# The merge's output projection by seven quarter-size products per pair of token blocks

**Trace summary.** How to read it: one execution, slowest core, us unless ns; L and a number is a source line. 1 busy time by engine, 2 the same in 40 slices (tenths; PEclk the granted TensorE clock), 3 DMA queues, 4 the chain that set the end, 5 groups by cost and what they waited for, 6 DMA issues and landing times. The chain is left out here.

```text
span 2454.4 us, 45084 instructions
## 1 busy us (share of the span) xinstructions
PE 2343.6 (95%) x16926; PEld 2069.5 (84%) x16926; DVE 1587.7 (65%) x4065; ACT 1130.4 (46%) x2381; POOL 268.3 (11%) x461
## 2 busy tenths in 40 slices
PE   5999999999999999999999999969998899999998
PEld 2777788888999999999999967648888699999886
DVE  6867676554453766767555377758996877665665
ACT  4444444444422444444444376737776533331323
POOL 0000000000121110110000000233321011111000
PEclk8999999999999999999999999989999699999999
DMA  7232323333432322233322290975565655556442
GB/s 263 95 112 95 112 101 106 105 118 108 170 101 82 101 99 92 102 117 98 112 94 98 77 370 36 338 243 153 162 189 195 203 156 181 172 159 219 141 142 99
DMA packets 231864, 350.78 MB, mean 143 GB/s; under 512 B 47830, under 2 KB 167230, under 8 KB 226400
## 3 DMA queue, kind: packets, MB, share of 16 engines
q1 hardware_dynamic: 175232, 217.09, 28.4%
q0 software_dynamic: 34400, 119.40, 12.7%
q10 hardware_dynamic: 22016, 11.40, 1.6%
HBM read 240.45 MB, written 107.39 MB: 142 GB/s over the span
## 5 line engine op out<-in xcount | busy, mean ns | idle before, releaser
L304 PE MATMUL ps_f<-m_lo,w_hi 128*128 128x272 f32 (+1 forms) x2436 | 790.0, 324 | 12.7 <-DVE m_lo L614 6.1
L304 PE MATMUL ps_f<-m_hi,w_hi 128*128 128x272 f32 (+1 forms) x2436 | 794.0, 326 | 0.0
L304 PE MATMUL ps_f<-m_hi,w_lo 128*128 128x272 f32 (+1 forms) x2436 | 785.2, 322 | 0.0
L304 PEld LDWEIGHTS ps_f<-m_lo,w_hi 128*128 128x128 f32 x2436 | 459.1, 188 | 67.6 <-issue 32.3
L304 PEld LDWEIGHTS ps_f<-m_hi,w_lo 128*128 128x128 f32 x2436 | 459.9, 189 | 37.0
L304 PEld LDWEIGHTS ps_f<-m_hi,w_hi 128*128 128x128 f32 x2436 | 459.0, 188 | 33.8
L678 DVE TENSOR_TENSOR stage<-partial,ps_f 128x512 f32<-128x512 f32 (+2 forms) x348 | 171.3, 506 | 318.8 <-PE ps_f L304 307.3
L429 ACT ACTIVATE partial<-ps_f 128x272 f32<-128x272 f32 (+1 forms) x348 | 160.8, 462 | 392.6 <-PE ps_f L304 390.9
L391 ACT ACTIVATE w_hi<-w_raw 128x512 fp32r<-128x512 f32 x348 | 213.1, 625 | 204.1 <-PE ps_f L304 128.1
L585 DVE TENSOR_TENSOR w_lo<-w_raw,w_hi 128x512 fp32r<-128x512 f32 x348 | 238.9, 687 | 85.1 <-ACT w_hi L391 81.5
L703 DVE SCALAR_TENSOR_TENSOR conv<-stage,side,conv 128x1024 f32<-128x1024 f32 x108 | 138.4, 1281 | 8.1 <-ACT conv L445 6.8
(11 more groups left out here) (531 smaller groups left out, 4433.2 us busy)
## 6 DMA issues: line engine op xcount, KB each, us to landing
w_raw<-in_w_feat SPq DMA_DIRECT2D x58, 1024.0 KB, 5.9
gates<-scratch_g_d SPq DMA_DIRECT2D x56, 256.0 KB, 3.1
z_f<-scratch_z_d ACTq DMA_DIRECT2D x13, 768.0 KB, 4.7
scratch_conv_d<-conv POOLq DMA_DIRECT2D x18, 544.0 KB, 3.0
scratch_conv_d<-conv POOLq DMA_DIRECT2D x18, 512.0 KB, 2.9
kc<-in_k_cache SPq DMA_DIRECT2D x8, 1152.0 KB, 15.0
vc<-in_v_cache POOLq DMA_DIRECT2D x8, 1152.0 KB, 16.9
w_ada<-in_w_ada SPq DMA_DIRECT2D x8, 1024.0 KB, 14.9
```

The source lines that it names most:

```text
L304: last = pe.matmul(out[:, 0:n], l[:, cols], r, start=start and k == 0 and nth == 0, stop=k == KH - 1 and nth == 2, skip_group_check=not start)
```

**Timings so far.**

| what | before |
|---|---|
| median of three executions | 2463.05 us (2454.89 to 2463.8) |
| the profiled execution: its time | 2456.28 us |
| the profiled execution: its span | 2454.4 us |
| PE busy | 2343.6 us (95%) |
| DVE (VectorE) busy | 1587.7 us (65%) |
| ACT (ScalarE) busy | 1130.4 us (46%) |
| POOL (GpSimd) busy | 268.3 us (11%) |
| mean granted clock of TensorE | 0.979 of full speed |

**Task.**

```python
merged = jax.nn.sigmoid(proj[..., COL_GA:COL_GB]) * branch_a + jax.nn.sigmoid(proj[..., COL_GB:]) * branch_b
out = merged @ w_o
x_new = layer_norm(DEEPNORM_ALPHA * x + gate * out, ln_g, ln_b)
```

**Patch.** The token blocks are taken in pairs. The merged rows of a pair (256 tokens x 1024) and `w_o` (1024 x 1024) are each cut into two by two quarters, and the product is made by the scheme of Strassen and Winograd with seven products of quarter size (128 tokens x 512 depth x 512 columns) in place of eight. GpSimd makes four sums of row quarters per pair (`sums`); ScalarE and VectorE split all seven forms of the rows (`high`, `low`); under the last group of the merge VectorE makes four sums of weight quarters in each of four depth slices and seven forms of the weights are split (`low_weights`, `high_weights`). Four of the seven products add up in one PSUM bank (bank 0), and ScalarE copies what stands there before each further one (`keep`: `p1`, `u2`, `u3`); VectorE joins these copies with the products of the other three banks (`join`). The work of `rest` is regrouped by pairs (`gate_pair`, `centre`, `finish_pair`). The 64 sample tokens take five plain quarter products (`samples`, 60 matmuls), the second half of the columns with the form `s1` and `s4` of the weights. There are two sets of four PSUM banks. `m_raw` holds one pair, of which the last quarter is loaded later (`load_late`). The rows of `w_o` are loaded as two rows of 128 per depth slice.

```diff
--- before.py
+++ after.py
@@ -3140,6 +3140,10 @@
 W_AHEAD = 4
 HI_AHEAD = 2
 FIRST_AT = (0, 3)
+HALF_D = D // 2
+PARTS = ("11", "12", "s2", "s1", "s3", "s4", "22")
+GROUP = (("11", "12", "s4"), ("s3", "s1", "s2", "22"))
+S_AT = {"s3": 0, "s1": 1, "s2": 2, "s4": 3}
 
...
+        NPR, NFORM, SAMPLES = NBLK // 2, len(PARTS), NBLK // 2
+        top_k, low_k = slice(0, KH), slice(KH, KT)
+        one, other = slice(0, P), slice(P, 2 * P)
+        quarter = {"11": m_raw[:, top_k, one], "12": m_raw[:, low_k, one], "21": m_raw[:, top_k, other], "22": m_raw[:, low_k, other]}
+        of_sum = lambda m: s_raw[:, S_AT[m]]
+        source = lambda i: of_sum(PARTS[i]) if PARTS[i] in S_AT else quarter[PARTS[i]]
+        form = lambda i: (near[:, i, 0], near[:, i, 1]) if i < 3 else (far[:, i - 3, 0], far[:, i - 3, 1])
+        row_sums = lambda p: len(S_AT) * (p + 1)
...
+        spots = [(None, first["chunks"][:, n]) for n in range(6)] + [(None, chunk_a[:, :]), (None, chunk_b[:, :])]
+        spots += [(f, x_) for f in range(NF) for x_ in slot_of(f)]
...
+                    spots = spots[2:]
+                    w_form[m, k] = hi_, lo_
...
+        set_of = lambda p: ps_p if p % 2 == 0 else ps_m
+        BANK = {"11": 0, "s2": 0, "s3": 0, "22": 0, "12": 1, "s1": 2, "s4": 3}
...
+            def load_early(p):
+                if p:
+                    sp.wait_ge(s_put, row_sums(p - 1))
+                    sp.wait_ge(f_lo, NFORM * (p - 1) + 2)
                 else:
                     sp.wait_ge(mm_done, NF * LAST)
...
+            def load_late(p):
+                if p:
+                    sp.wait_ge(f_lo, NFORM * p)
+                sp.dma_start(m_raw[:, low_k, other], merged_of(p, low_k, P, P)).then_inc(m_late, 16)
...
-            def project(b):
-                j = b % 2
-                pe.wait_ge(m_split[j], b // 2 + 1)
-                if b >= 2:
-                    od_steps.wait(pe, "gated", b - 2)
-                for h in range(2):
-                    for k in range(KT):
-                        cols = slice(512 * h, 512 * (h + 1))
-                        if b == 0 and h == 0:
-                            pe.wait_ge(w_lo_done, NF + k)
-                        m = slice(0, rows_of(b))
-                        last = mm3(pe, ps_o[j][m, h, :], (m_hi[:, j, k, m], m_lo[:, j, k, m]),
-                                   (w_hi[:, HI_AT[k], cols], w_lo[:, LO_AT[k], cols]), k == 0, k == KT - 1)
-                    if h == 0 and b == NB - 1:
...
+            def product(p, i):
+                m = PARTS[i]
+                out = set_of(p)[BANK[m]]
+                pe.wait_ge(f_lo, NFORM * p + i + 1)
+                if p == 0:
+                    pe.wait_ge(wf_lo, NFORM * (KH - 1) + nth_of[m] + 1)
+                if p == 1 and i == 0:
+                    pe.wait_ge(prod_done, NF * NSUP)
+                if p >= 2:
+                    if m == "11":
+                        od.wait(pe, "c21", p - 2)
+                    elif BANK[m]:
+                        oc.wait(pe, {"12": "c11", "s1": "c22", "s4": "c12"}[m], p - 2)
+                if m in ("s2", "s3", "22"):
+                    cp.wait(pe, {"s2": "p1", "s3": "u2", "22": "u3"}[m], p)
+                hi, lo = form(i)
+                for k in range(KH):
+                    (ah, al), (bh, bl) = (hi[:, k, :], lo[:, k, :]), w_form[m, k]
+                    begin = k == 0 and m not in ("s2", "s3", "22")
+                    pe.matmul(out[:, :], ah, bl, start=begin, stop=False, skip_group_check=True)
+                    pe.matmul(out[:, :], al, bh, start=False, stop=False, skip_group_check=True)
+                    last = pe.matmul(out[:, :], ah, bh, start=False, stop=k == KH - 1, skip_group_check=True)
+                last.then_inc(p_done, 1)
+
+            def samples():
+                rows_ = slice(0, SAMP)
+                pe.wait_ge(f_lo, NFORM * NPR + 2)
+                oc.wait(pe, "c11", NPR - 2)
+                od.wait(pe, "c21", NPR - 2)
+                times(ps_p[0][rows_, :], rows_, ((0, "11"), (1, "12")), 0, True, True).then_inc(last_done, 1)
+                times(ps_p[1][rows_, :], rows_, ((0, "11"), (0, "s1"), (1, "s4")), 0, True, True).then_inc(last_done, 1)
             for n in range(NSUP):
                 for f in range(NF):
...
 
...
@@ -3509,70 +3607,129 @@
...
+            def low_weights(k, g):
+                rows_free(dve, k, g)
+                (r1, r2), done = raw_rows(k), len(GROUP[1]) * k
+
+                def put(dst, a, b, op, n):
+                    tt(dst, a, b, op).then_inc(wf_sum, 1)
+                    dve.wait_ge(wf_sum, done + n)
+                if g == 1:
+                    dve.wait_ge(wf_lo, NFORM * k + len(GROUP[0]))
+                    put(r2[:, right], r2[:, right], r1[:, right], ALU.subtract, 1)
+                    put(r1[:, right], r1[:, right], r1[:, left], ALU.subtract, 2)
+                    put(r1[:, left], r2[:, right], r1[:, left], ALU.add, 3)
+                    put(r2[:, left], r2[:, left], r1[:, left], ALU.subtract, 4)
+                for m in GROUP[g]:
+                    hi, lo = w_form[m, k]
+                    dve.wait_ge(wf_hi, NFORM * k + nth_of[m] + 1)
+                    tt(lo, corner(k, m), f32(hi), ALU.subtract).then_inc(wf_lo, 1)
+
+            def low(p, i):
+                cols = slice(0, P if p < NPR else SAMP)
+                hi, lo = form(i)
+                dve.wait_ge(f_hi, NFORM * p + i + 1)
+                tt(lo[:, :, cols], source(i)[:, :, cols], f32(hi[:, :, cols]), ALU.subtract).then_inc(f_lo, 1)
...
+            def join(p, name):
+                Y, X, Z, V = set_of(p)
+                p1, u2, u3 = (kept[:, n, :] for n in range(3))
+                if name == "c11":
+                    if p:
+                        dve.wait_ge(y_out[0], 16 * p)
+                    dve.wait_ge(p_done, NFORM * p + 2)
+                    cp.wait(dve, "p1", p)
+                    ins = tt(y[:, 0, left], X[:, :], p1, ALU.add)
+                elif name == "t":
+                    dve.wait_ge(p_done, NFORM * p + 4)
+                    cp.wait(dve, "u2", p)
+                    ins = tt(y[:, 0, right], Z[:, :], u2, ALU.add)
+                elif name == "c22":
+                    if p:
+                        dve.wait_ge(y_out[1], 16 * p)
+                    cp.wait(dve, "u3", p)
+                    ins = tt(y[:, 1, right], Z[:, :], u3, ALU.add)
+                else:
+                    dve.wait_ge(p_done, NFORM * p + 6)
+                    oc.wait(dve, "t", p)
+                    ins = tt(y[:, 0, right], y[:, 0, right], V[:, :], ALU.add)
+                oc.done(ins, name)
+
...
+                dve.wait_ge(p_done, NFORM * p + 7)
...
-                oa_steps.wait(dve, "root", b)
-                do(dve.reciprocal(rstd[0:m], o_root[0:m]), "rstd")
-                od_steps.done(sts(out=yj, in0=centred[0:m], scalar=rstd[0:m], in1=ln_b[0:m, :], op0=ALU.mult, op1=ALU.add), "y")
+                oc.wait(dve, "c12", p)
+                do(tt(y[:, 1, left], set_of(p)[0][:, :], gate_p[:, left], ALU.mult), "c21", p)
+                do(tt(y[:, 0, :], y[:, 0, :], gate_p[:, :], ALU.mult), "g0", p)
+                do(tt(y[:, 1, right], y[:, 1, right], gate_p[:, right], ALU.mult), "g1", p)
+                for j in range(2):
+                    dve.wait_ge(x_in[j], 16 * (p + 1))
+                    do(sts(out=y[:, j, :], in0=x[:, j, :], scalar=ALPHA, in1=y[:, j, :], op0=ALU.mult, op1=ALU.add), f"sum{j}", p)
+
+            def centre(p):
+                dve.wait_ge(late_const, 32)
+                for j in range(2):
+                    oa.wait(dve, f"total{j}", p)
+                    do(dve.tensor_scalar(mean[:, j:j + 1], o_total[:, j:j + 1], -1.0 / D, None, ALU.mult), f"mean{j}", p)
+
+            def finish_pair(p):
+                for j in range(2):
+                    oa.wait(dve, f"squares{j}", p)
+                    do(sts(out=y[:, j, :], in0=y[:, j, :], scalar=mean[:, j:j + 1], in1=ln_g, op0=ALU.add, op1=ALU.mult), f"centred{j}", p)
+                    do(dve.tensor_scalar(var[:, j:j + 1], ssq[:, j:j + 1], 1.0 / D, LN_EPS, ALU.mult, ALU.add), f"var{j}", p)
+                    oa.wait(dve, f"root{j}", p)
+                    do(dve.reciprocal(rstd[:, j:j + 1], o_root[:, j:j + 1]), f"rstd{j}", p)
+                    do(sts(out=y[:, j, :], in0=y[:, j, :], scalar=rstd[:, j:j + 1], in1=ln_b, op0=ALU.mult, op1=ALU.add), f"y{j}", p)
+
+            def period(p):
+                if p:
+                    gate_pair(p - 1)
+                    low(p, 6)
+                low(p + 1, 0)
+                if p:
+                    centre(p - 1)
+                low(p + 1, 1)
+                if p:
+                    finish_pair(p - 1)
+                if p + 1 < NPR:
+                    low(p + 1, 2), low(p + 1, 3)
+                join(p, "c11"), join(p, "t")
+                if p + 1 < NPR:
+                    low(p + 1, 4)
+                join(p, "c22"), join(p, "c12")
```

(180 more changed lines are left out.)

197 lines of the change are left out of this document (96 added, 101 removed).

**Forecast.** VectorE takes the bound over from TensorE at 22.8 us a pair; six periods cost about 6 us more, first products wait about 7 us, summed as about +11 us. Forecast 2472 us, range 2455 to 2488.

**Effect.** Slower: a run takes 1.4% more time than it did.

The kernel became slower: 2489.32 us median (2487.82 to 2506.01, four executions) against 2461.98 us, ratio 1.0142 with a 95% interval of 1.0114 to 1.0169. The profiled execution took 2490.62 us with a span of 2488.8 us, 34.4 us more than the span before; the medians differ by 27.3 us, as the execution of the kernel before that was profiled was one of its quicker ones.

The account below looks back on a forecast made before the run.

Parts of the forecast that it names:

- TensorE's part: Projection: 84 fewer matmuls save 19 us, and TensorE's floor per pair falls from 21.8 to 19.0 us.
- The term that was mis-sized: VectorE's period per pair in the projection: 18.8 us busy, about 1.8 and some 2 us of waits, put at 22.8 us.
- The sum: All costs and savings over the kernel: about +11 us, partly within the spread of the times before.
- six periods: Projection: six pair periods of 22.8 us cost about 6 us more than before, so the saved 19 us is spent.
- The wait for ScalarE: Each pair: VectorE waits about 1.8 us for ScalarE's second total, copy and rounding; TensorE's third product waits for that copy.
- The transition: Merge's last group into projection: VectorE has 30 us of weight steps in place of 10; first products wait about 7 us.
- The ends: First and last periods of the projection: the copy's loop around them takes away what their shorter work would give.

**Why the prediction was wrong: VectorE's period was undersized.**

The prediction said 2472 us with a range of 2455 to 2488, and gave slower by over 0.5% and within 0.5% the same chance. The measured median is 2489.32 us against 2461.98 before, 1.4% slower. Its picture held: the bottleneck moves from TensorE to VectorE. The size of the pair's period was wrong, and the end of the kernel had no price.

**The main cause.** The change takes 84 of 816 matmuls away, 19 us at 0.227 us each, and gives VectorE so much more work per pair of blocks that VectorE sets the pace: 24.9 us per pair, measured from the first gating of pair 0 to that of pair 6, where TensorE had needed 21.8 us. Seven such pairs cost 19.6 us more than before, of 34.4 us between the two profiled spans; the last group of the merge cost 5.7, the first pair 3.0 and the end 4.4, and 1.7 us lay ahead of the change. In five pairs of the steady stretch VectorE waited for ScalarE and for stores and never for TensorE. Three experiments bear it out. With VectorE's two normalising passes halved, which are not on TensorE's way to its next product, the kernel took 2481.31 us. With GpSimd's sums cut to 8 of 128 tokens, which shortens VectorE's passes beside them, it took 2475.84 us. With those sums cut, the copy of the first product moved ahead in ScalarE's order and the stores of six pairs left out, it took 2456.34 us, as before the change, at a period of 20.1 us: the 13 us that the pairs then save are lost again ahead of them and behind them.

**TensorE's part: right.** The prediction took 19 us of matmuls away and a floor of 19.0 us per pair. Matmuls keep their distance of 0.227 us where TensorE runs freely.

**The term that was mis-sized: 22.8 us per pair, measured 24.9.** The prediction counted each of VectorE's passes at the length that it has alone (18.8 us a pair; its own numbers add up to 18.7), added 1.8 us and some 2 us of waits for ScalarE, and did not count two things.

First, the passes are longer while GpSimd computes. The four sums of row quarters on GpSimd stand right beside VectorE's gating and normalising. GpSimd in the changed kernel (start, length, what):

```profile
2342.30 1.29 POOL L3915 TENSOR_TENSOR s_raw<-m_raw 128x512 f32<-128x512 f32 x1 [6.02 <-DVE forms_far L3632]
2351.50 1.44 POOL L3915 TENSOR_TENSOR s_raw<-m_raw 128x512 f32<-128x512 f32 x1 [7.90 <-DMA m_raw<-scratch_merged_d]
2353.02 2.17 POOL L3915 TENSOR_TENSOR s_raw<-s_raw,m_raw 128x512 f32<-128x512 f32 x1
2355.26 1.29 POOL L3915 TENSOR_TENSOR s_raw<-m_raw,s_raw 128x512 f32<-128x512 f32 x1
```

VectorE in the same stretch:

```profile
2342.07 0.69 DVE L3666 TENSOR_TENSOR y_res<-ps_out,gate_p 128x512 f32<-128x512 f32 x1
...
2342.79 1.88 DVE L3667 TENSOR_TENSOR y_res<-y_res,gate_p 128x1024 f32<-128x1024 f32 x1
...
2352.20 1.83 DVE L3682 SCALAR_TENSOR_TENSOR y_res<-y_res,ln_mean,w_o_first 128x1024 f32<-128x1024 f32 x1 [0.39 <-ACT ln_junk L3844]
...
2355.33 2.30 DVE L3686 SCALAR_TENSOR_TENSOR y_res<-y_res,ln_rstd,w_o_raw 128x1024 f32<-128x1024 f32 x1
```

The gating with both operands in SBUF takes 1.23 us alone and 1.88 here. GpSimd's sum ends at 2343.59, and from there to the end of the gating (2344.67) it is 1.08 us, a little less than the pass takes alone: VectorE did next to nothing until GpSimd was done. The other way round, GpSimd's second sum takes 2.17 us instead of 1.29, and runs 1.16 us beyond the end of VectorE's normalising pass at 2354.03. The pass whose operand is in PSUM (L3666) keeps its 0.69 us beside GpSimd. Over this pair it is 0.65 (gating), 0.55 and 1.0 us (two normalising passes), 2.2 us together. With the small sums the passes measured 1.23 and 1.29 us again, and the period was 22.5 us, close to the 22.8 forecast. The Trainium skill, "SBUF — State Buffer", section "SBUF: two separate sides", says the same: a GpSimd instruction that reads SBUF and a VectorE instruction with two SBUF inputs share one port pair, and whichever starts first holds it for the whole instruction while "the other fully blocks". The trace agrees, by the end times just given.

Second, VectorE waits for its own results to be stored. `y` has one buffer per block, its passes end late in the period, and the next pair's joins write to it: 6.0 us of waiting in five pairs in the changed kernel, 1.2 a pair; other terms of the sum, such as the waits for roots and squares (1.7 a pair against some 2), came out smaller. With the copy of the first product moved forward in ScalarE's order the kernel took 2489.93 us, no less: this wait grew from 8.2 to 22.6 us over the whole projection. The prediction named no such loop. With the copy moved and the stores of six pairs left out the period was 22.4 us and the kernel took 2471.83 us.

The balance of these five pairs (length, then busy time of PE, PEld, DVE, ACT, POOL):

```profile
2317.00:2441.80 124.80, 105.69 (x427) 85.12 (x426) 100.60 (x132) 53.14 (x101) 37.93 (x30) 0.92 0.37 123
```

Per pair VectorE was busy 20.1 us and waited 4.4 us, and 0.5 us went in small gaps. Against the prediction that is 1.3 us more of busy time (the slowing of 2.2 us, less what half-width passes save by starting 0.60 us apart at 0.69 us each), 1.2 us for the stores and 0.6 us less for the other waits.

**The sum.** The prediction's six periods (6 us) and its 7 us of transition make 13 us, not the 11 that it writes, and its 2472 us stand 9 us above the 2463.05 us that it knew. The seven periods alone cost 19.6 us.

**The wait for ScalarE: right in kind.** The prediction put 1.8 us of waiting before the low part of the next pair's first form, since ScalarE first finishes the second total, the copy and the rounding. Measured 1.5 us in each of five pairs. It also said that TensorE's third product waits for the copy behind the totals: measured 19.1 us of waiting for that copy in five pairs, 5.6 us at the longest. VectorE set the pace all the same.

**The transition: nearly right in size, wrong in its place.** The prediction had the first products wait about 7 us behind the end of the merge's last group. They did not wait: the first of them starts 0.15 us after the group's last matmul. The delay fell on both sides of that point. The group itself took 5.7 us longer, as TensorE waited 2.9 us for VectorE's gating of the merge, which now stood behind the weights' sums and low parts, and then ran some 20 matmuls at the lower clock, 0.27 us apart instead of 0.15. The first pair took 3.0 us longer, as its third and fifth products waited 2.7 and 1.3 us for ScalarE's copies. VectorE ended its last sums of weights only at 2272.2 us and its rows' low parts later, the rest of the rows of the second pair was loaded behind them, and ScalarE waited for GpSimd's sums on them (7.0 us). With one depth slice of weights in place of four the kernel took 2481.33 us, 8 us less. The group's length of 41 us does not follow from the rows that it cites, which span 36.6 us and hold 84 of its 288 matmuls; the whole group took 42.2 us before the change.

**The ends.** The prediction had the first and last periods give nothing back and put no price on the end. Measured, the stage from the last pair's gating costs 4.4 us more than before: the pair's normalisation (14.5 us, two blocks at once) now lies between its products and the samples' last steps, and is a little longer than the samples' 60 matmuls.

**A low clock as the cause instead.** TensorE's granted clock in the steady part fell to 0.91. Behind four of its five waits there, which were 2.5 to 5.6 us long, some ten 128x512 matmuls took 0.63 us each instead of 0.39 and started 0.43 us apart instead of 0.23: the lower of the two levels, 1.2 GHz, in place of 2.4. Behind the fifth, of 2.3 us, they did not. One of the four:

```profile
2349.72 0.57 PE L3490 MATMUL ps_fm<-w_first_lo,forms_near 128*128 128x512 f32 x1 [4.13 <-ACT kept L3825]
...
2350.09 0.63 PE L3491 MATMUL ps_fm<-w_first_hi,forms_near 128*128 128x512 f32 x1
...
2350.52 0.63 PE L3492 MATMUL ps_fm<-w_first_hi,forms_near 128*128 128x512 f32 x1
```

The low clock is real, but it followed from the stalls and did not set the time: VectorE never waited for TensorE in these pairs, and where VectorE was relieved and the stalls shrank to 6 us in all, the clock stood at 1.00 in the same stretch. What the slow matmuls cost by themselves was not measured.

**What to carry to other kernels.**

Before trading matmuls for sums, joins and splits, add up the other engines' program for one period, in order, with every wait, and compare it with TensorE's new floor and not with its old time; here VectorE already had 12.5 us of passes in a period of 21.8 and got over 5 more. Elementwise work moved to GpSimd isn't free for VectorE when both have their operands in SBUF: count its time as VectorE's too, or place it beside VectorE's passes from PSUM. When a wait is removed and the time stays, look for the wait that grew: loops of nearly equal length (engine order, buffer until its store has landed, late loads) have to be shortened together.

**What the runs showed of the hardware that was not expected.**

- VectorE passes with two operands in SBUF and GpSimd's elementwise instructions run one after the other, not beside each other: 1.88 us for 1.23, 2.30 for 1.29 on VectorE, 2.17 for 1.29 on GpSimd.
- VectorE's half-width passes (128x512, 0.69 us each) start 0.60 us apart when they don't depend on each other and 0.72 us apart when each waits for the one before.
- The stores of `y` took 3.5 us in the median from issue to landing, and 5.4 us in the run whose changed order issued them closer behind the loads of rows; that the loads are the reason was not tried.
